# A four-mixer decoder trunk: the RWKV output is normed chunk by chunk, with gate, scale and bonus combined ahead on GpSimd, and its transposes move ahead of a product of w_out

### What does this kernel compute?

```python
mean = jnp.mean(y, axis=-1, keepdims=True)
var = jnp.mean(jnp.square(y - mean), axis=-1, keepdims=True)
y = (y - mean) * lax.rsqrt(var + RWKV_GN_EPS) * ln_w + ln_b
y = y + jnp.sum(r * k * r_k, axis=-1, keepdims=True) * v
return (y.reshape(b_, s_, GROUP_WIDTH) * g).astype(dtype)
```

### Which lines change?

`rwkv_output` works on each chunk by itself, up to the write of its half of the mix; in layer 0 the weight sums stand between chunk 0's whole chain and chunk 1. `mix_ready` is now raised twice in a layer. Gate, scale and bonus are combined ahead: `d_bt` becomes ln_w x g, `d_rk` becomes (bonus x v + ln_b) x g, by a new GpSimd function of four operations behind the rotation. VectorE then needs one multiplication and one addition instead of five operations. Each power works on four columns instead of eight. TensorE's transposes of the RWKV mix stand ahead of the last part of w_out 0. `weight_difference(1)` waits for `h_summed`. One row load of the first expert is issued behind `mix_ready`, since it overwrites the new operands, and there is one more warm-up product.

```diff
@@ SyncE
             expert_rows_b(0, 0)
-            expert_rows_b(0, 1)
             wait_slots(3)
...
-            sp.wait_ge(sem("mix_ready"), DEPTH)
+            sp.wait_ge(sem("mix_ready"), NT * DEPTH)
+            expert_rows_b(0, 1)
             expert_rows_b(0, 2)
@@ TensorE
-                w_out_products(l, 0, (0, 1, 2, 3))
-                pe.wait_ge(sem("mix_ready"), l + 1)
+                w_out_products(l, 0, (0, 1, 2))
+                pe.wait_ge(sem("mix_ready"), NT * (l + 1))
                 mix_to_features(3, l)
+                w_out_products(l, 0, (3,))
                 w_out_products(l, 3, (0, 1, 2, 3))
@@ GpSimd
+            def gated_bonus(l):
+
+                g3 = d_g.rearrange("p (t n) -> p t n", t=NT)
+                u3 = d_rk.rearrange("p (t n) -> p t n", t=NT)
+                link(g.tensor_tensor(heads(d_rk), heads(d_v), along(bonus, HD), ALU.mult))
+                link(g.tensor_tensor(u3, u3, over(row("ln_b"), NT), ALU.add))
+                link(g.tensor_tensor(u3, u3, g3, ALU.mult))
+                g.tensor_tensor(d_bt.rearrange("p (t n) -> p t n", t=NT), over(row("ln_w"), NT), g3, ALU.mult).then_inc(
+                    sem("bonus_gated"), 1)
...
                 rotate(l)
+                wait_evacuated(pool, "BON", l)
+                wait_evacuated(pool, "G", l)
+                wait_evacuated(pool, "VT", l)
+                gated_bonus(l)
                 power(h_ms, h_rstd)
                 power(h_ms, h_rstd)
                 if l == 0:
                     pool.wait_ge(sem("window_done"), 1)
                     weight_difference(0)
-                power(h_ms, h_rstd)
+                for c in range(NT):
+                    power(h_ms[:, 4 * c:4 * c + 4], h_rstd[:, 4 * c:4 * c + 4])
                 row_powers()
                 if l == 0:
+                    pool.wait_ge(sem("h_summed"), 4)
                     weight_difference(1)
@@ VectorE, rwkv_output
-                y = normed[:, 0, :]
                 for c in range(NT):
                     if l == 0 and c == 1:
                         first_weight_sums(0)
                         last_weight_sum(0)
+                    y = normed[:, 0, c * GW:(c + 1) * GW]
+                    squares = normed[:, 1, c * GW:(c + 1) * GW]
+                    sums, mean, scale = [ap[:, 4 * c:4 * c + 4] for ap in (h_ss, h_ms, h_rstd)]
                     wait_full(dve, f"Y{c}", l)
-                    frees(v.tensor_copy(y[:, c * GW:(c + 1) * GW], bank(f"Y{c}", l)[:, 0:GW]), f"Y{c}", l)
+                    frees(v.tensor_copy(y, bank(f"Y{c}", l)[:, 0:GW]), f"Y{c}", l)
                     wait_evacuated(dve, f"Y{c}", l)
-                link(v.tensor_reduce(h_ss, heads(y), AX_X, ALU.add))
-                link(v.tensor_scalar(h_ms, h_ss, 1.0 / HD, None, ALU.mult))
...
-                link(tt(y2, y2, over(row("ln_w"), NT), ALU.mult))
-                link(tt(y2, y2, over(row("ln_b"), NT), ALU.add))
-                link(tt(heads(normed[:, 1, :]), heads(d_v), along(bonus, HD), ALU.mult))
-                link(tt(y, y, normed[:, 1, :], ALU.add))
-                tt(tok[:, :, 3 * GW:4 * GW], y2, d_g.rearrange("p (t n) -> p t n", t=NT),
-                   ALU.mult).then_inc(sem("mix_ready"), 1)
+                    link(v.tensor_reduce(sums, heads(y), AX_X, ALU.add))
+                    link(v.tensor_scalar(mean, sums, 1.0 / HD, None, ALU.mult))
+                    link(tt(heads(y), heads(y), along(mean, HD), ALU.subtract))
+                    link(tt(squares, y, y, ALU.mult))
+                    link(v.tensor_reduce(sums, heads(squares), AX_X, ALU.add))
+                    root(v.tensor_scalar(mean, sums, 1.0 / HD, GN_EPS, ALU.mult, ALU.add))
+                    link(tt(heads(y), heads(y), along(scale, HD), ALU.mult))
+                    if c == 0:
+                        dve.wait_ge(sem("bonus_gated"), l + 1)
+                    link(tt(y, y, d_bt[:, c * GW:(c + 1) * GW], ALU.mult))
+                    tt(tok[:, c, 3 * GW:4 * GW], y, d_rk[:, c * GW:(c + 1) * GW], ALU.add).then_inc(sem("mix_ready"), 1)
@@ constants
-WARM_UP_SHORT = 35
+WARM_UP_SHORT = 36
```

More of the change, by code:

```diff
@@ L2124, in rwkv_output @@
-                link(tt(heads(y), heads(y), along(h_rstd, HD), ALU.mult))
-                y2 = y.rearrange("p (t n) -> p t n", t=NT)
-                link(tt(y2, y2, over(row("ln_w"), NT), ALU.mult))
-                link(tt(y2, y2, over(row("ln_b"), NT), ALU.add))
-                link(tt(heads(normed[:, 1, :]), heads(d_v), along(bonus, HD), ALU.mult))
-                link(tt(y, y, normed[:, 1, :], ALU.add))
-                tt(tok[:, :, 3 * GW:4 * GW], y2, d_g.rearrange("p (t n) -> p t n", t=NT),
-                   ALU.mult).then_inc(sem("mix_ready"), 1)
+                    link(v.tensor_reduce(sums, heads(y), AX_X, ALU.add))
```

### What does the profiler show before the change?

The page is one execution under the profiler, slowest core; times in us unless marked ns, Lnnn a source line. Parts: engine busy times, 40 slices in busy tenths (PEclk is TensorE's granted clock), DMA queues, the critical chain, the costliest instruction groups (busy, mean ns, idle before and its releaser), DMA issues.

```text
span 962.8 us, 28494 instructions
## 1 busy us (share of the span) xinstructions
PE 942.8 (98%) x12806; PEld 748.1 (78%) x12806; DVE 380.4 (40%) x799; ACT 182.1 (19%) x400; POOL 134.8 (14%) x154
## 2 busy tenths in 40 slices
PE   9999999899999999999999999899999999999996
PEld 7887875599999744788787559778778696969692
DVE  3415665676666555340566343022121213030204
ACT  3345241211011000224524221010000001010102
POOL 2000511123333322000052010000000000000000
PEclk9999999999999999999999999999999999999999
DMA  9843201445555545444310597989999999999931
GB/s 315 270 132 131 89 2 45 135 132 173 176 177 177 219 175 175 131 134 132 132 62 3 205 411 284 382 321 403 397 401 399 399 387 411 386 413 387 400 126 44
DMA packets 90114, 223.18 MB, mean 232 GB/s; under 512 B 6080, under 2 KB 53952, under 8 KB 89920
## 3 DMA queue, kind: packets, MB, share of 16 engines
q1 hardware_dynamic: 86528, 212.29, 59.2%
q0 software_dynamic: 1680, 5.90, 2.5%
q10 hardware_dynamic: 1840, 4.00, 1.2%
HBM read 215.89 MB, written 6.29 MB: 231 GB/s over the span
## 4 chain that ended last, share of the span: by engine, by line
PE 95%; ACT 2%; DVE 1%; issue 1%; POOL 0%; DVEq 0%; POOLq 0%; ACTq 0%
PE bank L629 93%; PE bank L640 1%; PE bank L1264 1%; ACT arena L1553 0%; PE bank L1008 0%; ACT hT L1408 0%; ACT arena L1550 0%; ACT arena L1413 0%; DVE tok L1813 0%; POOL small L1642 0%; PE bank L976 0%; DVE x_sb L1787 0%; DVE arena L2019 0%; ACT hT L1413 0%; PE bank L779 0%
## 5 line engine op out<-in xcount | busy, mean ns | idle before, releaser
L629 PE MATMUL bank<-arena 128*64 128x96 f32 (+6 forms) x8592 | 505.0, 276 | 4.9 <-issue 2.7
L629 PEld LDWEIGHTS bank<-arena 128*64 128x64 f32 (+4 forms) x8592 | 380.3, 136 | 128.1 <-issue 106.0
L629 PE MATMUL bank<-hT,arena 128*64 128x128 f32 (+2 forms) x1548 | 164.5, 307 | 1.5 <-ACT hT L1408 0.9
L629 PEld LDWEIGHTS bank<-hT,arena 128*64 128x64 f32 (+2 forms) x1548 | 145.5, 152 | 16.4 <-issue 4.4
L1787 DVE TENSOR_TENSOR arena<-arena 128x512 f32<-128x512 f32 (+3 forms) x135 | 122.7, 924 | 51.1 <-ACT arena L1413 26.3
L629 PE MATMUL bank<-arena,hT 128*128 128x256 f32 (+3 forms) x556 | 135.3, 405 | 1.6 <-ACT hT L1413 1.4
L629 PEld LDWEIGHTS bank<-arena,hT 128*128 128x128 f32 (+2 forms) x556 | 88.8, 181 | 38.3 <-issue 26.5
L1787 DVE TENSOR_TENSOR arena<-arena,bank 128x128 f32<-128x128 f32 (+3 forms) x135 | 49.2, 392 | 134.4 <-ACT arena L1616 106.1
L629 PE MATMUL bank<-tok,arena 128*64 128x128 f32 x1408 | 81.0, 273 | 0.0
L629 PEld LDWEIGHTS bank<-tok,arena 128*64 128x64 f32 x1408 | 78.2, 137 | 0.0
L1413 ACT COPY arena<-bank 128x512 f32<-128x512 f32 (+2 forms) x63 | 31.0, 496 | 172.8 <-PE bank L629 170.6
(11 more groups left out here) (203 smaller groups left out, 522.2 us busy)
## 6 DMA issues: line engine op xcount, KB each, us to landing
arena<-in_moe_w SPq DMA_DIRECT2D x128, 704.0 KB, 10.9
arena<-in_moe_w SPq DMA_DIRECT2D x40, 1024.0 KB, 8.6
arena<-in_ffn_w SPq DMA_DIRECT2D x33, 1024.0 KB, 5.3
arena<-in_w_in SPq DMA_DIRECT2D x22, 1024.0 KB, 5.2
arena<-in_w_out SPq DMA_DIRECT2D x8, 1024.0 KB, 4.9
arena<-in_moe_w SPq DMA_DIRECT2D x8, 512.0 KB, 12.2
arena<-in_w_in SPq DMA_DIRECT2D x2, 1088.0 KB, 5.4
consts<-in_consts SPq DMA_DIRECT2D x1, 1330.5 KB, 7.5
```

What stands on the lines that cost most here:

```text
L629: return nc.tensor.matmul(o, lhsT, rhs, start=start, stop=stop, skip_group_check=True)
```

### How long did it take before?

| | |
|---|---|
| median of 3 runs | 967.23 us (963.81 to 968.17) |
| the profiled execution | 964.62 us, its span 962.8 us |
| TensorE busy | 942.8 us, 98% |
| VectorE, ScalarE, GpSimd busy | 380.4, 182.1, 134.8 us |
| granted TensorE clock | 0.999 |
| HBM traffic | 231 GB/s over the span |

### Did it help?

The kernel needs nearly the same time, 0.36% less.

The changed kernel takes 961.23 us in the median of 22 runs (959.77 to 964.86), the kernel before 964.89 in 22 (963.19 to 968.48): a ratio of 0.9964, 95% interval 0.9954 to 0.9975, or 3.5 us less (2.4 to 4.4). The forecast change was -2.2 us and "within 0.5%"; the measured -0.36% is within 0.5%, and the time lies in the range of 960.8 to 967.6, close to its lower end. Some 60% more came than was forecast.

A forecast was written before the change was run, and what follows sets the result against it. TensorE, at work 942.8 of 962.8 us, was taken as the bound. Terms -1.35 - 1.42 + 0.5 + 0.1 = -2.2 us, applied to 964.62 and 967.23, gave 962.4 and 965.0; 964.5 was taken, range 960.8 to 967.6.

The forecast's parts named there:

- The tail of TensorE: Around w_out 0's last part in both layers: the moved transposes remove the idle 0.67 us behind them, twice, -1.35 us.
- The mix in time: Both chunks of the RWKV mix ready before the moved transposes at 172.9 us: done by 170.3, some 2.6 us ahead.
- The GpSimd job moved: Layer 0: weight_difference(1) behind h_summed frees VectorE's row scalings, TensorE's 1.42 us wait goes, later weight sums cost 0: -1.42 us.
- The new GpSimd job: Four GpSimd products behind the rotation hold VectorE about 1.0 us, so TensorE starts late: +0.25 us per layer, +0.5.
- Rival (a): The new GpSimd job costs nothing, by TensorE's slack or VectorE's second operation going first: -2.7 us, 964.0; chance 0.15.
- The small edits: One more warm-up product, +0.1 us (0 to 0.2); the moved row load and four operations removed from VectorE's tail, 0.
- The pauses without a cause: TensorE's three unexplained pauses, up to 1.2 us, fall differently as the instruction stream shifts: 1.25 us either way.
- rival (e): TensorE's unexplained pauses fall differently as the instruction stream shifts: 1.25 us either way, 963.2 to 965.7; chance 0.15.
- The base: Time the sum was applied to: profiled execution 964.62 us gives 962.4, median 967.23 gives 965.0; 964.5 taken between them.

The follow-up runs named there:

- The order alone: The kernel before with only TensorE's transposes moved ahead of w_out 0's last part, norm unchanged: 966.09 us, ratio 1.0014 to before.
- the old order in the changed kernel: The changed kernel with TensorE's transposes back behind all of w_out 0, everything else kept: 961.5 us, ratio 0.9973 to the kernel before.
- the longer job: The changed kernel with one more GpSimd product of 128x1024 ahead of the four new operations: 964.35 us, ratio 0.9992 to the kernel before.

### Why was the prediction right where it was, and wrong where it was?

The direction, the class and the mechanism of the two main gains were right. The sum was too small: it came out at two thirds of what was measured, since three terms (the tail, the new job, the warm-up) were mis-sized and one gain was not in it. That the time still lies in the range is in part luck: the base was 1.8 us too high and the gain too small, both to the same side, and 961.23 is only 0.4 us above the range's lower end.

- **The tail of TensorE**, forecast -1.35, measured -0.94 and -0.88, together -1.82. The order alone and the old order in the changed kernel show that it needs the new order and the earlier mix together. I had counted only the idle 0.67 us, twice. The row of four transposes says 0.60 us, but the next product starts 0.44 us after them when nothing holds it. The distance from start to start (1.27 against 0.44, which is 0.83) is the term, not the idle time. Another 0.1 is in the row behind the pause: its 16 records took 7.07 us up to the next row's start (175.94 to 183.01), and 20 take 8.68 without a pause, which is 6.94 for 16.
- **The mix in time**, right with more room: 169.4 instead of 170.3. That VectorE's saving buys only the right to move the transposes held, and more strictly than I had seen: each half of the saving alone buys it, so the new GpSimd job, its wait and the moved row load were not needed.
- **The GpSimd job moved**, forecast -1.42, measured -1.49. The weight sums took 5.78 us, forecast 3.74 + 2.1, and TensorE did not wait for them.
- **The new GpSimd job**, forecast +0.5, measured 0. The slack of 0.8 us in TensorE was right (0.78 by the longer job). The hold was wrong: I let the job's first product begin when VectorE's first operation ended, and hold VectorE 1.0 us; it started at 122.74, under VectorE's first operation, and was over at 123.96, so it held the second one, started at 123.10, only 0.66. Rival (a), that the job costs nothing, came true by the slack alone; its other half, that VectorE's second operation goes first, did not.
- **The small edits**: the warm-up product cost nothing measurable, forecast +0.1. The moved row load made no wait: TensorE's list has none on it.
- **The pauses without a cause**: I gave them 1.25 us either way, as rival (e), and left them out of the sum. Columns g and h together span 85.7 to 87.8 us in the executions at 0.998 or more, so that size is right. Most of it, in column g, varies from execution to execution of one kernel. But 0.57 us of it, column h, is a gain that belongs to the change: the one more warm-up product brings it with the old order as well (44.92). So rival (e) was true for that part, and the edit that I had put at a cost of 0.1 us was worth more than it cost. What I did not see is the cliff beside it: 14 products more, and the loop costs more than 40 us.
- **The base**: I took the profiled execution (clock 0.999) for a fast sample and the median of three runs for the usual one. Of 22 runs the median is 964.9, near the profiled execution. The clocks of the three are not on record, but all 25 later executions of this kernel above 966 us stood at 0.996 or less, so the 967.23 probably was one with a fallen clock. Against the 964.9, -2.2 would have been 962.7, so of the 3.3 us between 964.5 and 961.23 some 1.8 come from the base and 1.5 from the terms. The terms as measured (-1.82, -1.49, 0 and the -0.57 of column h) add up to -3.9, 1.7 below the forecast sum and inside the measured interval.

### What carries over to other kernels?

Size a stall by the distance between the starts of the instructions around it, not by its idle time: overlap and restart come back as well. When one engine's job holds up another, it can be moved to where its victim has slack, and the slack can be measured by making the job longer on purpose. After an edit that adds or moves instructions ahead of a loop, look at the packets of the instruction queue: if they grow by a constant for each pass, the loop is being loaded again. And compare the first pass by itself: here it differed from kernel to kernel by where the instructions stand.

### What did the runs show of the hardware?

- The expert loop's instructions were loaded once (54 packets for the whole kernel, none after the first pass) or again in every pass (118), by nothing but the count of instructions ahead of the loop; that cost 41 and 48 us of 965. Where all was loaded once, the stretch from the first pass to the second still took 45.49, 45.21 or 44.92 us by the order and the count.
- The granted clock fell to 0.50 behind pauses of only 0.56 and 1.05 us, in some executions and not in others, and stayed there for some 3.4 and 6.8 us (from the windows above) while TensorE was busy. With short idle products in these pauses and 14 less at the start, 12 of 12 executions had a mean clock of 0.997 or more.
- A scalar_tensor_tensor with SBUF inputs was held by 0.66 us beside one GpSimd product of 128x512 and by 1.52 beside one of 128x1024. In both it ended 0.3 us behind the product's recorded end (124.25 behind 123.96, 126.34 behind 126.06), where it takes 0.48 us alone. Additions with one operand in PSUM kept their 0.42 us while the job ran.
